# A state recurrence with its own tokens laid out by step: eight full scan steps in place of sixteen half steps

### Which function is being tuned?

```python
h = rmsnorm(x) @ w_in                # -> u, z_a, q, k, v, z_b, g_a, g_b
# S5 branch: 64 groups of 16 channels, 64 complex states each
bu = einsum('blgc,gpc->blgp', u, bb)
h_t = lam * h_(t-1) + bu_t           # complex, for every token t
y = Re(h @ c) + d_skip * u
g = gelu(y)
br_a = g * sigmoid(g @ w_glu + b_glu) * silu(z_a)
br_b = attention(q, k, v) * silu(z_b)
mixed = sigmoid(g_a) * (br_a @ w_out_a) + sigmoid(g_b) * (br_b @ w_out_b)
out = x + mixed @ w_o
```

### Which lines change?

The 80 own tokens of `u_own` and `H` lie in the order (step, block) in place of (block, step): a scan step reads and writes runs of ten neighbouring elements where it had every eighth. `evac_u` writes `u_own` in the new order and the Gelu puts the tokens back in their own. `scan` works on all 32 pairs at once, in eight steps, each whole behind one unit (49, 50, 52, 53, 55, 56, 58, 60); the first waits for `BU3`. Stages between the halves of a unit are gone.

```diff
--- before.py
+++ after.py
@@ -793,7 +793,8 @@
 
             def gelu():
                 act.wait_ge(skip_done, 1)
-                A(gT[:].rearrange("p t n -> p (t n)"), t1[:], ACT.Gelu).then_inc(gelu_done, 1)
+                A(gT[:].rearrange("p t (k s) -> p t k s", s=STEP), t1[:].rearrange("p (t s k) -> p t k s", s=STEP, k=OCH),
+                  ACT.Gelu).then_inc(gelu_done, 1)
                 act.wait_ge(gelu_done, 1)
                 A(g_hi[:], gT[:], ACT.Copy).then_inc(g_hi_done, 1)
 
@@ -891,13 +892,9 @@
             def ts(out, a, c1, c2, o1, o2=None):
                 st.inc(v.tensor_scalar(out, a, c1, c2, o1, o2) if o2 is not None else v.tensor_scalar(out, a, c1, None, o1))
 
-            between = {}
-
             def lo(n):
 
                 for h in range(2):
-                    if h and n in between:
-                        between[n]()
                     i = 2 * n + h
                     c = slice(PART * h, PART * h + PART)
                     dve.wait_ge(w_hi_done, i + 1)
@@ -1038,24 +1035,21 @@
                     st.wait()
                 v.memset(signal[:, 6:7], 0.0).then_inc(par_done, 1)
 
-            def cmul(out, a, lam, pairs, n, add=None, stages=(0, 1, 2)):
-
+            def cmul(out, a, lam, pairs, n, add=None):
 
                 lr, li = (l[:, pairs].unsqueeze(2).unsqueeze(3).broadcast_to([P, pairs.stop - pairs.start, 2, n])
                           for l in lin(lam))
                 count = (pairs.stop - pairs.start) * 2 * n
                 x, w = (t[:, 0:count].rearrange("p (j r n) -> p j r n", r=2, n=n) for t in (t1, t2))
-                for stage in stages:
-                    if stage == 0:
-                        tt(x, a, lr, ALU.mult)
-                        tt(w, a, li, ALU.mult)
-                    elif stage == 1 and add is not None:
-                        tt(x, x, add, ALU.add)
-                    elif stage == 2:
-                        tt(out[:, :, 0], x[:, :, 0], w[:, :, 1], ALU.subtract)
-                        tt(out[:, :, 1], x[:, :, 1], w[:, :, 0], ALU.add)
-                    if len(stages) > 1 and (stage != 1 or add is not None):
-                        st.wait()
+                tt(x, a, lr, ALU.mult)
+                tt(w, a, li, ALU.mult)
+                st.wait()
+                if add is not None:
+                    tt(x, x, add, ALU.add)
+                    st.wait()
+                tt(out[:, :, 0], x[:, :, 0], w[:, :, 1], ALU.subtract)
+                tt(out[:, :, 1], x[:, :, 1], w[:, :, 0], ALU.add)
+                st.wait()
 
             def powers(b, i):
 
@@ -1083,7 +1077,9 @@
                     st.inc(v.tensor_tensor(ev[:].rearrange("p s k -> p k s")[:, n * h:n * h + n],
                                            ps[:, 2 + h, 0:HALF].rearrange("p (k s) -> p k s", s=STEP),
                                            rv[:, HALF * h:HALF * h + HALF].rearrange("p (k s) -> p k s", s=STEP), ALU.mult))
-                v.tensor_tensor(u_own[:, m], ps[:, 3, MAIN0:HALF], rv[:, HALF + MAIN0:TOK], ALU.mult).then_inc(u_free, 1)
+                v.tensor_tensor(u_own[:, m].rearrange("p (s k) -> p k s", s=STEP),
+                                ps[:, 3, MAIN0:HALF].rearrange("p (k s) -> p k s", s=STEP),
+                                rv[:, HALF + MAIN0:TOK].rearrange("p (k s) -> p k s", s=STEP), ALU.mult).then_inc(u_free, 1)
                 st.wait()
                 dve.wait_ge(u_free, m + 1)
                 v.memset(signal[:, 3:4], 0.0).then_inc(u_ready, 1)
@@ -1152,20 +1148,16 @@
                     for k in ((), (1, 2, 3), (4, 5, 6))[i]:
                         join(est[:, :, :, k + 1:k + 2], est[:, :, :, k:k + 1], "l8", vo[:, :, :, k:k + 1])
 
-            def scan(half, j, stage):
-
-
-                rows = slice(PAIRS // 2 * half, PAIRS // 2 * half + PAIRS // 2)
-                h = H[:, rows].rearrange("p a r (k s) -> p a r k s", s=STEP)
-                if stage == 0 and j == 0:
-                    dve.wait_ge(misc_free, TASK["BU%d" % (2 * half + 1)] + 1)
-                st.wait()
-                cmul(h[:, :, :, :, j], est[:, rows] if j == 0 else h[:, :, :, :, j - 1], "l1", rows, OCH,
-                     add=h[:, :, :, :, j], stages=(stage,))
-                if half and j == STEP - 1 and stage == 2:
-                    st.wait()
-                    for i, t in enumerate((CHUNK - 1, OWN - 1)):
-                        st.inc(v.tensor_copy(h_fin[:, i], H[:, :, :, t]))
+            def scan(j):
+
+                every = slice(0, PAIRS)
+                h = H[:].rearrange("p a r (s k) -> p a r s k", s=STEP)
+                if j == 0:
+                    dve.wait_ge(misc_free, TASK["BU3"] + 1)
+                cmul(h[:, :, :, j], est[:] if j == 0 else h[:, :, :, j - 1], "l1", every, OCH, add=h[:, :, :, j])
+                if j == STEP - 1:
+                    for i, k in enumerate((CHUNK // STEP - 1, OCH - 1)):
+                        st.inc(v.tensor_copy(h_fin[:, i], h[:, :, :, j, k]))
                     st.wait()
                     v.memset(signal[:, 5:6], 0.0).then_inc(h_ready, 1)
 
@@ -1327,10 +1319,8 @@
                 put(41 + i, lambda i=i: carry(i))
             put(48, lambda: weigh(0))
             put(50, lambda: weigh(1))
-            for i, n in enumerate((44, 45, 46, 47, 48, 49, 50, 51, 52, 53, 54, 55, 56, 57, 59, 61)):
-                put(n, lambda i=i: scan(i // STEP, i % STEP, 0))
-                between[n + 1] = lambda i=i: scan(i // STEP, i % STEP, 1)
-                put(n + 1, lambda i=i: scan(i // STEP, i % STEP, 2))
+            for j, n in enumerate((49, 50, 52, 53, 55, 56, 58, 60)):
+                put(n, lambda j=j: scan(j))
             put(57, gate_o)
             put(59, brb_rest)
             put(64, skip)
```

### Where does the old version spend its time?

One profiled execution on the slowest core, in us unless ns is written; L12 is line 12 of the kernel. 1 busy time (PEld: TensorE's weight loads), 2 busy tenths in 40 slices (PEclk: granted clock), 3 DMA queues, 4 the chain that ended last, 5 costly groups with the idle time before them and its releaser, 6 DMA issues.

```text
span 500.9 us, 6994 instructions; the slowest of 8 cores (494.2 to 500.9 us)
## 1 busy us (share of the span) xinstructions
PE 432.7 (86%) x2704; PEld 310.3 (62%) x2704; DVE 423.9 (85%) x714; ACT 292.1 (58%) x392; POOL 21.9 (4%) x42
## 2 busy tenths in 40 slices
PE   0559999989999999999979576887899889999884
PEld 0238788978989989876655243434465556556552
DVE  4899979984987867868899999999996989998772
ACT  3987684252551451548974569554666676756650
POOL 2000000010100000010300000000000000000000
PEclk9869999999999999999988899999999999999988
DMA  8999992687967656659964555587689999999960
GB/s 225 341 337 310 250 300 81 196 247 181 234 207 180 206 190 165 237 172 263 316 253 164 171 196 190 202 277 253 194 294 323 319 328 319 340 343 344 327 239 13
DMA packets 27152, 121.83 MB, mean 243 GB/s; under 512 B 11072, under 2 KB 11392, under 8 KB 13856
## 3 DMA queue, kind: packets, MB, share of 16 engines
q1 hardware_dynamic: 24688, 113.62, 70.3%
q0 software_dynamic: 2432, 7.78, 6.0%
HBM read 117.36 MB, written 4.01 MB: 242 GB/s over the span
## 4 chain that ended last, share of the span: by engine, by line
PE 46%; DVE 35%; DMA 12%; issue 3%; ACT 2%; SPq 1%; POOL 0%; DVEq 0%; ACTq 0%
PE ps L385 42%; DVE w_lo L904 17%; DMA raw<-in_wts 12%; DVE t L889 9%; DVE H L889 2%; PE ps L456 2%; PE ps L467 1%; ACT w_hi L645 1%; PE ps L507 1%; DVE sp_x L889 1%; DVE mixed_b L1285 1%; SPq L280 1%; DVE est L889 1%; DVE ga L1283 0%; PE ps L592 0%
## 5 line engine op out<-in xcount | busy, mean ns | idle before, releaser
L904 DVE TENSOR_TENSOR w_lo<-raw,w_hi 128x1024 fp32r<-128x1024 f32 x204 | 241.0, 1220 | 29.1 <-ACT w_hi L645 28.0
L645 ACT ACTIVATE w_hi<-raw 128x1024 fp32r<-128x1024 f32 x204 | 204.6, 1053 | 85.1 <-DMA raw<-in_wts 42.9
L385 PE MATMUL ps<-w_hi,x_hiB 128*80 128x512 f32 (+2 forms) x256 | 105.3, 411 | 49.9 <-DVE w_lo L904 49.9
L385 PE MATMUL ps<-w_hi,x_loB 128*80 128x512 f32 (+2 forms) x256 | 101.6, 397 | 0.0
L385 PE MATMUL ps<-w_lo,x_hiB 128*80 128x512 f32 (+2 forms) x256 | 101.3, 396 | 0.0
L385 PEld LDWEIGHTS ps<-w_hi,x_hiB 128*80 128x80 f32 (+1 forms) x256 | 40.5, 158 | 80.2 <-DVE w_lo L904 49.4
L385 PEld LDWEIGHTS ps<-w_lo,x_hiB 128*80 128x80 f32 (+1 forms) x256 | 40.5, 158 | 20.6 <-issue 3.5
L385 PEld LDWEIGHTS ps<-w_hi,x_loB 128*80 128x80 f32 (+1 forms) x256 | 40.7, 159 | 15.9 <-issue 2.7
L385 PE MATMUL ps<-x_hiA,w_hi 128*128 128x264 f32 x128 | 36.8, 288 | 1.4 <-DVE w_lo L904 1.4
L385 PE MATMUL ps<-x_loB,w_hi 128*128 128x264 f32 x128 | 36.6, 286 | 0.0
L385 PE MATMUL ps<-x_hiB,w_lo 128*128 128x264 f32 x128 | 36.5, 285 | 0.0
(11 more groups left out here) (338 smaller groups left out, 619.0 us busy)
## 6 DMA issues: line engine op xcount, KB each, us to landing
raw<-in_wts SPq DMA_DIRECT2D x102, 1024.0 KB, 8.1
x_rawB<-in_xB SPq DMA_DIRECT2D x4, 528.0 KB, 13.6
x_rawA<-in_xA SPq DMA_DIRECT2D x4, 528.0 KB, 25.8
u_scr<-ev POOLq DMA_DIRECT2D x8, 264.0 KB, 4.7
ub<-u_scr SPq DMA_DIRECT2D x32, 66.0 KB, 6.0
f_scr<-fsb POOLq DMA_DIRECT2D x1, 1024.0 KB, 12.7
cst<-in_c_in POOLq DMA_DIRECT2D x1, 1024.0 KB, 8.6
bias<-f_scr POOLq DMA_DIRECT2D x2, 384.0 KB, 6.8
```

What stands on the lines that cost most here:

```text
L385: ins = mm(out, l, r, start=first and i == 0, stop=last and i == 2)
L645: A(w_hi[i % HIS][:], raw[n % RAWS][:, PART * h:PART * h + PART], ACT.Copy).then_inc(w_hi_done, 1)
L904: v.tensor_tensor(w_lo[n % RAWS][:, c], raw[n % RAWS][:, c], w_hi[i % HIS][:].bitcast(F32), ALU.subtract).then_inc(w_split, 1)
```

### How long did it take before?

| what | value |
|---|---|
| time, median of 3 runs | 502.51 us (501.69 to 503.74) |
| span of the profiled execution, slowest core | 500.9 us |
| spans of the 8 cores | 494.2 to 500.9 us |
| TensorE busy | 432.7 us (86%) |
| VectorE busy | 423.9 us (85%) |
| ScalarE busy | 292.1 us (58%) |
| bytes moved | 121.83 MB, mean 243 GB/s |

### Did it help?

Faster: a run takes 1.1% less time than it did.

The changed kernel takes 497.12 us (median of 4 runs, 496.65 to 497.52) against 502.38 us before: a ratio of 0.9892, with a 95% interval of 0.9876 to 0.9909. That is 5.3 us faster, where 8.2 were forecast, and inside the range of 488.5 to 500.5. The profiled execution spans 494.9 us; TensorE is busy for 432.5 us, VectorE for 407.6 (16.3 less than before), ScalarE for 292.9. In what follows, the low part of a unit is what VectorE makes of its 1 MB of weights (`w_lo`), and the read-out of H is the block of matmuls that `task_Y` starts with (L592).

A forecast was written before the change was run, and what follows sets the result against it. VectorE was taken to bound 244 to 366 us, the weight stream the rest. Unit 62 split 8.7 us earlier, less about 0.5 for copies and Gelu, gave 8.2 us, all kept: 494.3 us, range 488.5 to 500.5.

The forecast's parts named there:

- VectorE sets the pace in the stretch: Between 244 and 366 us VectorE is nearly always busy, 37.65 of 38 us from 305 to 343, and bounds the kernel.
- What a dense step costs, by instruction: Scan on VectorE: 0.82 us per 640-element instruction, 0.485 per 320-element one; eight full steps 27.4 us against 51.8 before.
- The rival, that short runs of ten elements are as slow as the stride: Scan: a step takes 5 us, eight take 40, and the kernel ends at 507 us; slower was given 0.06.
- The waits that come back: VectorE, units 44 to 49: idle about 2 us after unit 46, 1.6 for unit 48, about 5 after unit 49.
- The start of the scan at 301.4 us: The first full step, after unit 49 and the wait for the last copy of H, starts at 301.4 us.
- 25 us of steps: Scan on VectorE: the eight full steps take 25 us between the scan's start and unit 62's split.
- The comparison with 366.0 us: End of the VectorE stretch: unit 62 is split at 357.3 us in place of 366.0, 8.7 us earlier.
- All of it kept, since the later part follows unit 62 at the same rate: After unit 62: the whole 8.2 us gain lasts to the kernel's end.
- The small costs: The strided copies of u and the permuted Gelu: about 0.5 us taken off the gain of 8.7 us.

### Why was the prediction right in direction and 3 us too high in gain?

The main cause of the measured outcome is that two opposite effects came together. With the dense order of tokens alone, and the old schedule, the kernel took 486.92 us, a gain of 15.7 us: the scan's instructions on VectorE, which sets the pace of this stretch, fell from 0.78 to 0.49 us (products, 320 elements) and from 0.475 to 0.317 us (160 elements). With the new schedule alone, over the old order, it took 512.21 us, a loss of 9.6 us; its trace has three waits of VectorE for ScalarE, 9.0 us in all, that the old schedule had filled with scan work. Together they leave about the 5.3 us that the whole change brought.

In the points below, a unit is 1 MB of weights, and its low part is what VectorE makes of it for TensorE. The read-out is the block of matmuls that reads the finished states H (L592). Stretches given from unit 44 on are medians of the eight cores, where nothing else is said.

- **VectorE sets the pace in the stretch: right.** With the dense order alone VectorE took 79.0 us from unit 44 to unit 62 in place of 94.1, and waited only 0.8 us there; the read-out came 15.1 us earlier, and the kernel ended 15.7 us earlier.
- **What a dense step costs, by instruction: right.** 0.82 us was reckoned for 640 elements and 0.485 for 320, and 0.817 to 0.825 and 0.489 were measured. The rival, that short runs of ten elements are as slow as the stride, falls.
- **The waits that come back: right in place and size.** About 2, 1.6 and 5 us were forecast and 2.45, 1.53 and 4.94 measured. The third is on the path: with the last copy of H put ahead of the normalising it fell to 0.6 us, and the read-out of H came 4.0 us earlier.
- **The start of the scan at 301.4 us: the agreement is luck.** It measured 301.38 us, but the core profiled after began unit 44 at 272.8 us and the core of the forecast at 270.9. From unit 44 the forecast had 30.5 us to the first step and the trace 28.6. Of the 1.9 us between them, 1.5 are the scan's first pieces behind units 44 and 45, which the change leaves out and the prediction kept in its reckoning: it took over 284.8 us for ScalarE's return to the weights as it stood before.
- **What a step costs on the path: undersized.** "25 us of steps" took each at 3.1 us; it measured 3.38 us, 27.0 for eight. In a step that stands in one piece the dependent instructions start 0.86 us apart, the two independent products 0.74, and nothing fills the difference. With the stages spread among the weights, a step took 3.02 us. The low parts and small work behind the first step took 31.9 us in place of 30.9. From the first step to unit 62's low part that makes 59.0 us where 55.9 were forecast.
- **The comparison with 366.0 us: wrong.** The text set the new time of unit 62's low part, 357.3 us, against 366.0, but at 366.0 the kernel before copied its final states; unit 62's low part had been ready at 365.1. It was ready at 360.35 in the changed kernel. From the start of unit 44's low part the two differ by (365.10 - 270.92) - (360.35 - 272.80) = 6.6 us, and that is what VectorE gained in place of 8.7: 1.9 more by the earlier start, 3.1 less by the steps and the work between them, 0.9 less by this comparison. The median of the cores is 6.5 us.
- **"All of it kept, since the later part follows unit 62 at the same rate": this step failed.** The read-out waits for TensorE and not for VectorE alone. The last step in one piece let TensorE wait 3.0 us; it then ran 3.2 us at a granted clock of 0.50, the 1.2 GHz level, with the 24 matmuls of units 61 and 62 still to do. The read-out began 3.9 us after unit 62's low part, against 1.6 before, so 2.3 of VectorE's 6.5 us were lost there. Some 1.5 us of it is the low clock: on the one core where the clock stayed at 1.00, the read-out began 2.4 us after. Some 1.5 us came back after the read-out, which took 128.9 us to the end in place of 130.4, so in the end some 0.8 us was lost. This and the 2.2 us by which VectorE gained less than forecast make up the 2.9 us that are missing, within 0.1 us.
- **What spreading the stages gives.** With the three stages of each step spread again among the weights the kernel took 491.79 us, 5.3 less than the changed one. Of these, 2.5 us are filled waits on VectorE and 2.0 the shorter catching up, less 1.0 given back after the read-out; the rest was not pinned down.
- **The small costs: undersized.** The copies of u rose from 0.234 to 0.309 us (eight of them, 0.6 us) and the permuted Gelu from 0.738 to 1.432 us, 1.3 us in all where 0.5 were allowed. How much of it lies on the path was not tested.

What remains open: why a read-out that begins late behind unit 62 is followed by a shorter rest. The cores of one execution differ by more than these 1.5 us, so its size is uncertain. From unit 44 to the end the changed kernel is 5.7 us shorter by the medians of the cores, and by the times it gained 5.3; the difference is smaller than that between the cores of one execution (490.2 to 494.9 us).

### What carries over to other kernels?

An access pattern and a schedule that are changed together can hide each other: a data layout that made the limiting engine's instructions about a third cheaper was worth 15.7 us, and two thirds of it went into a schedule that was changed so that the wide form could be used. Try the layout under the old schedule first. When small pieces of work are gathered into one block on the engine that feeds another, ask first what those pieces were filling: here VectorE's waits for ScalarE's exponentials and copies of H, 8.9 us. Then ask how long the engine that is fed starves: here TensorE waited 3.0 us, its clock fell, and it caught up 2.3 us late, of which some 0.8 us was left at the end.

### What was not expected of the hardware?

- The Gelu over 640 elements that reads its input with a step of ten words took 1.432 us on ScalarE, and 0.738 us in order: 1.08 ns more an element.
- The stride of eight words, which added 0.29 us to a VectorE product of 320 elements (0.9 ns an element), cost its writes about as much. 160 elements written to every eighth word took 0.475 us and in runs of ten 0.317 us, so 1.0 ns more an element. With 320 elements, in the new schedule over the old order, it was (0.740 - 0.489) / 320 = 0.8 ns more.
- After an idle time of only 3.0 us TensorE's granted clock was at 0.50 on seven of the eight cores, and matmuls of 512 columns started 0.43 us apart until it rose, 3.2 us later on the slowest core. On the eighth core, after 1.70 us, it stayed at 1.00. In the kernel before, an idle time of 2.59 us (at 348.1 us) was also followed by matmuls 0.43 us apart.
